# A two-layer streaming encoder on eight cores: later weight loads, two norms summed by TensorE, head statistics two chunks behind

**Profile.** One profiled execution on the slowest core, in us unless ns is written; L12 is line 12 of the kernel. 1 busy time (PEld: TensorE's weight loads), 2 busy tenths in 40 slices (PEclk: granted clock), 3 DMA queues, 4 the chain that ended last, 5 costly groups with the idle time before them and its releaser, 6 DMA issues.

```text
span 2168.8 us, 34696 instructions; the slowest of 8 cores (2161.9 to 2168.8 us)
## 1 busy us (share of the span) xinstructions
PE 1974.7 (91%) x11759; PEld 1008.3 (46%) x11759; DVE 883.1 (41%) x1751; ACT 767.9 (35%) x1585; POOL 301.8 (14%) x367
## 2 busy tenths in 40 slices
PE   0688999988999999999688799999799999999998
PEld 0345444434544444443245455554465555555544
DVE  1345342165465133227444244224645651243226
ACT  1565431044332243104565633103534322332113
POOL 1111100231000210122111200022300002100110
PEclk9989999999999999999888999999899999999999
DMA  8521544325433544436803053332164324433212
GB/s 173 102 40 21 81 76 78 64 34 90 77 62 71 93 78 78 78 68 160 157 4 67 3 95 60 71 57 44 32 117 92 64 46 86 79 67 71 51 38 88
DMA packets 39234, 157.96 MB, mean 73 GB/s; under 512 B 6280, under 2 KB 10760, under 8 KB 28552
## 3 DMA queue, kind: packets, MB, share of 16 engines
q0 software_dynamic: 22784, 129.15, 34.5%
q1 hardware_dynamic: 16280, 26.60, 4.2%
HBM read 273.86 MB, written 11.80 MB: 132 GB/s over the span
## 4 chain that ended last, share of the span: by engine, by line
PE 78%; DVE 6%; ACT 6%; issue 5%; POOL 2%; DMA 2%; ACTq 0%; DVEq 0%; SPq 0%; POOLq 0%
PE pb L927 21%; PE pb L937 21%; PE pb L991 8%; PE pb L961 8%; PE pb L969 7%; PE pb L814 3%; DVE nT L1182 2%; PE pb L953 2%; PE pb L917 2%; POOL rstd L1377 1%; DMA wr<-w_q 1%; DVE ad L1270 1%; ACT sq L1007 1%; PE pb L980 1%; PE pb L842 1%
## 5 line engine op out<-in xcount | busy, mean ns | idle before, releaser
L927 PE MATMUL pb<-nT,wr 128*128 128x512 bf16 (+1 forms) x2560 | 472.5, 348 | 0.2 <-ACT nT L1068 0.2
L937 PE MATMUL pb<-arena,wr 128*128 128x512 bf16 (+1 forms) x2560 | 471.9, 348 | 0.0
L927 PEld LDWEIGHTS pb<-nT,wr 128*128 128x128 bf16 x2560 | 229.1, 98 | 242.0 <-issue 0.5
L937 PEld LDWEIGHTS pb<-arena,wr 128*128 128x128 bf16 x2560 | 228.8, 98 | 241.9
L1251 DVE TENSOR_TENSOR arena<-ad 128x512 bf16<-128x512 f32 x320 | 191.6, 615 | 285.0 <-ACT ad L1117 285.0
L1117 ACT ACTIVATE ad<-pb 128x512 f32<-128x512 f32 x320 | 163.9, 532 | 300.0 <-PE pb L927 298.2
L1007 ACT ACTIVATE sq<-hT 128x512 bf16<-128x512 f32 (+1 forms) x203 | 112.9, 559 | 423.6 <-DVE hT L1262 349.7
L969 PE MATMUL pb<-nT,wr 128*128 128x512 bf16 (+1 forms) x960 | 193.6, 350 | 6.2 <-ACT arena L1145 6.2
L961 PE MATMUL pb<-wr,nT 128*128 128x384 bf16 x1088 | 184.5, 333 | 5.8 <-DVE nT L1182 5.8
L1260 DVE TENSOR_TENSOR tp<-pb,rstd 128x512 f32<-128x512 f32 (+1 forms) x80 | 48.9, 611 | 339.6 <-PE pb L937 339.3
L1377 POOL TENSOR_TENSOR rstd<-rstd,sq 128x512 f32<-128x512 f32 (+1 forms) x126 | 127.9, 1015 | 402.6 <-ACT sq L1007 397.6
(11 more groups left out here) (123 smaller groups left out, 1736.6 us busy)
## 6 DMA issues: line engine op xcount, KB each, us to landing
wr<-w POOLq DMA_DIRECT2D x64, 1024.0 KB, 8.8
wr<-w_v POOLq DMA_DIRECT2D x16, 768.0 KB, 7.7
wr<-w_u POOLq DMA_DIRECT2D x16, 768.0 KB, 7.0
wr<-w_x POOLq DMA_DIRECT2D x16, 768.0 KB, 6.9
hT<-xT SPq DMA_DIRECT2D x32, 256.0 KB, 8.7
wr<-w_g POOLq DMA_DIRECT2D x8, 1024.0 KB, 8.8
yT<-hT SPq DMA_DIRECT2D x32, 256.0 KB, 2.4
wr<-w_q POOLq DMA_DIRECT2D x4, 1024.0 KB, 13.6
```

What stands on the lines that cost most here:

```text
L927: ins = pe.matmul(out[:, 0:n], w[:, kc, f % 4 * 128:(f % 4 + 1) * 128], nT[:, kc, t0:t0 + n], start=(kc == 0), stop=(kc == 7))
L937: ins = pe.matmul(out[:, 0:n], w[:, f, :], hid[:, f, t0:t0 + n], start=(f == 0), stop=(f == 31))
```

**Old kernel.**

| | us |
|---|---|
| median of 3 runs | 2168.99 |
| lowest run | 2168.3 |
| the profiled execution's own time | 2169.92 |
| its span, slowest core (core 6) | 2168.8 |
| spans of the eight cores | 2161.9 to 2168.8 |

**Reference program.**

```python
def trunk(x, p, cache_k, cache_v, ...):
    h = x
    for i in range(2):                      # layer 0: attention, layer 1: gMLP
        n = rms_norm(h, g_mix[i])
        if i == 0:
            y, nk, nv = attention_mixer(n, ...)   # qkv = n @ w_qkv; q, k = rms_norm per head of 64;
                                                  # window 128, ALiBi, sinks; y = o @ w_o
        else:
            y, vr = gmlp_mixer(n, ...)            # z = gelu(n @ w_uv); v = rms_norm(v);
                                                  # s = tril(w_s) @ v + b_s; y = (u * s) @ w_out
        h = h + y
        n = rms_norm(h, g_ffn[i])
        h = h + jnp.square(jax.nn.relu(n @ ffn_w1[i])) @ ffn_w2[i]
        gate = jax.nn.sigmoid(rms_norm(h, g_ple[i]) @ ple_w_gate[i])
        h = h + gate * (p[i] @ ple_w_proj[i])
    return h, ...
```

**Modification.** It does three things. The six first weight loads are split: three before GpSimd's walk, then `cbias`, and the other three after the last sum of stage 0's norm of token group 1. For the phases `gn` (the norm ahead of the gMLP, built up in layer 0's gate) and `n0` of group 0 (a stage's first norm), GpSimd adds nothing: each of the eight squares goes into a slot of the ring and through its own ones matmul, eight of them accumulating in one PSUM bank. The head statistics of group 0 follow two chunks behind the projection instead of one, and that group's projections take five PSUM banks where they took three.

```diff
+def by_chunk(ph, gi):
+    return ph == "gn" or ph == "n0" and gi == 0
+
 def norm_tail(st, ph, gi, lag=0):
-    out = [[] for _ in range(lag)] + [[("nm", st, ph, gi), ("rs", st, ph, gi)]]
+    out = [[] for _ in range(lag)] + [([] if by_chunk(ph, gi) else [("nm", st, ph, gi)]) + [("rs", st, ph, gi)]]
...
 def qkv_bundles(st, gi, n, halo=False):
-    chunks = [("kp", st, gi, p) for p in range(2)]
-    tiles = [0] if halo else list(tiles_of(*groups_of(st)[gi]))
-    cost = 8 * max(n, 128)
-    for c in chunks:
-        out.append(([c + (0,)] + wait + [c + (1,)], cost))
-        wait = [("hb",) + c]
-    for t in tiles:
-        out.append(([("vp", st, gi, t)] + wait, 8 * 256))
-        wait = []
-    if not halo:
-        for c in range(8):
-            q = ("qp", st, gi, c)
-            out.append(([q + (0,)] + wait + [q + (1,)], cost))
-            wait = [("hb",) + q]
-    out.append((wait, 0))
+    lag = 2 if gi == 0 else 1
+    for c in [("kp", st, gi, p) for p in range(2)]:
+        out.append(([c + (0,), c + (1,)], 8 * n))
+        wait.append(("hb",) + c)
+    for t in tiles_of(*groups_of(st)[gi]):
+        out.append(([("vp", st, gi, t)] + wait[:1], 8 * 256))
+        wait = wait[1:]
+    for q in [("qp", st, gi, c) for c in range(8)]:
+        due = len(wait) - lag + 1
+        out.append(([q + (0,)] + wait[:max(due, 0)] + [q + (1,)], 8 * n))
+        wait = wait[max(due, 0):] + [("hb",) + q]
+    out += [([w], 512) for w in wait]
     return out
...
 def ple_bundles(st, l, gi, n, wait):
         if l == 0 and dc >= 1:
             steps.append(("sq", st, "gn", gi, dc - 1))
+        if l == 0 and dc >= 2:
+            steps.append(("nm", st, "gn", gi, dc - 2))
...
-    return out, [[("sq", st, "gn", gi, 7)], []] + norm_tail(st, "gn", gi) if l == 0 else []
+    if l == 1:
+        return out, []
+    tail = norm_tail(st, "gn", gi)
+    return out, [[("sq", st, "gn", gi, 7)], [("nm", st, "gn", gi, 6)], [("nm", st, "gn", gi, 7)] + tail[0]] + tail[1:]
...
 def stage_order(st):
-        out += [("sq", 0, "n0", 0, c) for c in range(8)]
+        for c in range(8):
+            out += [("sq", 0, "n0", 0, c), ("nm", 0, "n0", 0, c)]
...
             gates[4 + c].append(("sq", 1, "n0", 0, c))
+            gates[6 + c].append(("nm", 1, "n0", 0, c))
...
 # tabulate
-                take(s[:4], pool)
+                take(s[:4], [0, 1, 2, 6, 7] if s[2] == 0 else pool)
...
-            take(s, pool)
+            take(s, [0, 1, 2, 6, 7] if s[2] == 0 else pool)
...
 # pe_program, "nm"
-                pe.wait_ge(sus, SU[last])
-                pe.matmul(pb[b][:, 0:n], ones_d[:], sqr[(RING[last] - 1) % 3][:, 0:n], start=True, stop=True).then_inc(stat, 1)
+                sq = ("sq", st, ph, gi) + (chunk or (7,))
+                if chunk:
+                    pe.wait_ge(sqs, SQ[sq])
+                else:
+                    pe.wait_ge(sus, SU[sq])
+                pe.matmul(pb[b][:, 0:n], ones_d[:], sqr[(RING[sq] - 1) % 3][:, 0:n], start=chunk in ((), (0,)), stop=chunk in ((), (7,))).then_inc(stat, 1)
...
 # pool_program
-            if i == 3:
-                pool.dma_start(out=bias4[:], in_=cbias).then_inc(bl, 16)
-                for c in range(8):
-                    pool.wait_ge(xl[1][c], 16)
             pool.dma_start(out=wview(name, st, a, f), in_=src).then_inc(wl[i % NWB], 16)
-            if i == NWB - 1:
-                load_p(0, 0)
-
-        for i in range(NWB):
+
+        for i in range(3):
             load_block(i)
-        after = {}
+        pool.dma_start(out=bias4[:], in_=cbias).then_inc(bl, 16)
+
+        after = {("sq", 0, "n0", 1, 7): [3, 4, 5]}
...
         for s in ORDER:
-            if s[0] == "sq" and s[4] > 0:
+            if s[0] == "sq" and s[4] > 0 and not by_chunk(*s[2:4]):
...
             for i in after.pop(job, []):
                 load_block(i)
+                if i == NWB - 1:
+                    load_p(0, 0)
```

More of the change, by code:

```diff
@@ L416, in tabulate @@
             region = (2 if s[3] == "h" else s[3], s[2].startswith("pn"))
-            if s[4] == 0:
+            if by_chunk(*s[2:4]):
+                nring += 1
+                RING[s] = nring
+                RINGREL[nring] = ("nm",) + s[1:]
+            elif s[4] == 0:
                 ACCREL[s] = user.get(region)
@@ L423, in tabulate @@
                 RINGREL[nring] = s if s[4] < 7 else ("nm",) + s[1:4]
-            if s[4] == 7 and region[1]:
+            if s[4] == 7 and region[1] and not by_chunk(*s[2:4]):
                 user[region] = s
@@ L429, in tabulate @@
             bank = 5 if s[2] == "nh" else 3 if s[2] in ("n0", "fn0") else 3 + s[3]
-            take(("rs",) + s[1:4], [bank])
+            if len(s) == 4 or s[4] == 0:
+                take(("rs",) + s[1:4], [bank])
             STAT.mark(s)
@@ L786, in pe_program @@
             if k == "nm":
-                _, _, ph, gi = s
+                ph, gi = s[2:4]
                 n = span(st, gi)[1]
                 b, use = BANK["rs", st, ph, gi]
-                if use > 1:
+                chunk = s[4:]
+                if use > 1 and chunk in ((), (0,)):
                     pe.wait_ge(ev[b], use - 1)
-                last = ("sq", st, ph, gi, 7)
-                pe.wait_ge(sus, SU[last])
-                pe.matmul(pb[b][:, 0:n], ones_d[:], sqr[(RING[last] - 1) % 3][:, 0:n], start=True, stop=True).then_inc(stat, 1)
+                sq = ("sq", st, ph, gi) + (chunk or (7,))
[4 more added lines that the diff above has]
+                pe.matmul(pb[b][:, 0:n], ones_d[:], sqr[(RING[sq] - 1) % 3][:, 0:n], start=chunk in ((), (0,)), stop=chunk in ((), (7,))).then_inc(stat, 1)
             elif k in ("kp", "qp"):
@@ L1046, in act_program @@
                     act.wait_ge(hs, H["w2", st, int(ph[2]), c, gi])
-                if c == 0:
+                if c == 0 and not by_chunk(ph, gi):
                     if ph == "fn1" and st == NST - 1:
@@ L1073, in act_program @@
                 b, use = BANK[s]
-                act.wait_ge(stat, STAT["nm", st, ph, gi])
+                act.wait_ge(stat, STAT[("nm", st, ph, gi) + ((7,) if by_chunk(ph, gi) else ())])
                 act.activation(r, pb[b][:, 0:n], AF.Ln, bias=epsb[:], scale=1.0).then_inc(ev[b], 1)
```

**Effect.** The kernel now needs 1.4% less time.

The changed kernel takes 2139.13 us (median of 4 runs) where the kernel before, beside it, takes 2168.64: a ratio of 0.9863, 95% interval 0.9841 to 0.9886, so 29.5 us less, and within 2%. The profiled execution took 2139.82 us, its span 2138.7 us.

The account below looks back on a forecast made before the run. TensorE, busy 91% of the span, was taken as the bound, losing time only where it idles. From 2169 us: start -33, head statistics -6 and -4, clock +1.5, gate +2, giving 2130; 8 in 10 between 2118 and 2145.

Parts of the forecast that it names:

- The start: Before TensorE's first matmuls: moved sums and loads shrink the idle hole, second k chunk's square about 33 us earlier, at 37.0.
- Head statistics two chunks behind, with five banks: Projections, both stages: shorter waits for squares, statistics and banks; 6 us less in stage 1, 4 in stage 0.
- The clock: Stage 0: sparse work before the head statistics may leave the clock low at first, giving 1.5 us back.
- The gate: Gates' norms: 7 more matmuls per large group, 6 us, half hidden, less a GpSimd step each: net 2 us more.
- Late weights and shared banks: Stage 0: late w_o or FFN weights and attention's banks 6 and 7 stall away the gain, about 2172 us; no own chance.

**Why the prediction was right, and where it was not.**

The forecast was 2130 us, range 2118 to 2145, most likely within 2%; measured were 2139.13 us (before: 2168.64). Direction and class were right, the saving was 29.5 us where 38.6 were forecast, and two of its terms were wrong, in opposite directions: the head statistics cost about 17 us that the forecast did not have, and the gates gave about 9 us that it did not have either. That the sum still falls into the range is in part luck.

**Main cause.** The time falls because TensorE's idle start shrinks. The kernel before issued six weight loads ahead of GpSimd's own work and let the fourth wait for the second token group's x, until 47.5 us; GpSimd's sums for the first norm came only then, and the first matmul at 58.9 us. With the loads moved, the first projection starts at 20.3 us and group 1's at 81.3 where it was 118.7: 37.4 us, of which about 4 are the head statistics'. The place of the loads is enough for it: with the first norm given back to GpSimd the first q chunk still came at 41.4 us (77.6 before), and the two fastest runs took 2138.3 and 2139.5 us. TensorE's sums are not: with the six loads put back ahead and the sums left with TensorE that chunk came at 52.6 us, and the kernel took 2152.2 us.

**The start (forecast 33 us, right).** The forecast said that the hole does not close: ScalarE works in program order and stands in the halo's first square until that x lands at 36.4 us, so the second k chunk's square comes 33 us earlier. It started at 36.58 where it was 70.20, 33.6 us, and ScalarE's wait of 11.81 us for the halo's x is in the trace. With that x requested earlier, 7.3 us more went.

**Head statistics two chunks behind, with five banks (forecast 10 us less; the step that failed).** The forecast counted what the part does to group 0, and there the gain came: 3.9 us in stage 0 (group 1 begins at 81.26 us, and at 85.17 with this part undone), and 4.6 in stage 1 (39.2 to 34.6 us from the stage's first projection to the last statistics). It came from other waits than the forecast had it in stage 1: the six waits of 0.41 us went (the forecast counted seven), but of the 3 us that it took off the waits around the v tiles only 1.3 did (3.92 to 2.62 us).

What the forecast passed over is what the part does to the other groups, in two ways. The rewritten order moves group 1's statistics too. The old order put those of the first k chunk in the middle of the second; the new one puts them behind the first v tile. Group 1 has three banks, so its second v tile now waits for the whole chain (2.89 and 2.19 us in stage 0, 2.71 and 3.49 in stage 1), and the mean granted clock of the stretch (1 is 2.4 GHz, 0.5 is 1.2) was 0.69 in stage 0, where it had been 0.81. With only group 1's order put back the kernel took 2125.5 us: the slip costs 13.7 us.

And the five banks shift the turn of the three that the others share, so that in stage 1 the sample tokens' last q chunk sits in the bank that w_o takes next. That stretch takes 8.8 us where it took 5.1, 3.7 us more; with group 1's order put back it takes 9.9 us, against 5.1 with the whole part undone. So not all of group 0's 8.5 us reaches the end: with group 1's order right the kernel is only 4.8 us below the one without the part (6.3 us on the median of the profiled cores). The waits and the banks are read from the traces and the kernels; no run moved that chunk alone to another bank. As it was made the part lost 9 us, since without it the kernel took 2130.0 and 2130.5 us. The reading that would have caught both: for each group, write down which bank the next step needs and which step frees it, in the new order, for every caller of the changed function and every user of the ring of banks.

**The clock (forecast 1.5 us back in stage 0).** No run prices this term. From the second k chunk's statistics to the halo's projections the mean granted clock was 0.88 (0.94 before), and the stretch was still 5.0 us shorter (22.6 us where it was 27.7).

**The gate (forecast 2 us more; sign wrong).** The forecast priced seven more matmuls a group, half hidden by the 35.6 us that TensorE already waits in all gates, and left VectorE's durations as they were. But those matmuls fall into waits, and GpSimd's absence makes VectorE faster: its addition of two SBUF tensors took 932 ns beside GpSimd's sums and 692 ns without them, sixteen times in stage 0's gate, 3.8 us, and VectorE is what TensorE waits for. In layer 0's gate, over both stages, TensorE's waits ahead of the gate's matmuls fell from 25.8 to 6.8 us, while those ahead of the ones matmuls rose from 1.7 to 11.3 us: 9.4 us less in all. With the gate's norm given back to GpSimd the kernel took 2145.5 and 2148.3 us, 6 to 9 us more. The Trainium skill, "SBUF — State Buffer", section "SBUF: two separate sides", says that VectorE and GpSimd share one port pair, held for a whole instruction, and that VectorE needs it when it has two SBUF inputs and GpSimd reads SBUF. The trace agrees in both halves: the addition with two SBUF inputs ranged from 692 to 1533 ns and is 691 to 693 ns alone, and the product with one input in PSUM kept its 682 and 686 ns.

**Late weights and shared banks (the forecast's way to 2172 us).** Neither happened as it was told. No wait of TensorE for a weight load shows in attention or the FFN, and with group 1's order put back the loads run at a DMA share of 1.01 through the same stretch, which is 1.3 us longer than in the kernel before. TensorE's waits at the products with v and the transposes of stage 0's attention, which use banks 6 and 7, are 7.0 us in all where they were 6.9. The banks did cost time, but through the ring of three, as said.

**Sum.** Start 33.6, group 0's statistics 8.5, gates about 7, less 13.7 for group 1 and 3.7 for the sample tokens: about 32, where 29.5 were measured. The last 2 us were not taken apart.

**What to carry to other kernels.**

A load issued from a compute engine's queue, with a wait before it, holds all of that engine's work behind it: here GpSimd stood 37.2 us in such a wait. Look for the engine that stands in a DMA issue while others wait for its sums. When an order is rewritten for one case, check every caller of the function by its own bank count, for a bank that comes free one step later there bares the whole chain that frees it. Giving one group banks of its own also shifts the turn in which the others get theirs, so look at what takes the next bank after them. And before pricing work moved off GpSimd as matmuls added, look at what VectorE does beside it: its addition took 932 ns beside GpSimd's sums and 692 ns alone.

**What the runs showed of the hardware.**

- VectorE's 128x512 f32 addition of two SBUF tensors: 692 ns alone, up to 1533 ns beside GpSimd's sums of the same shape, which themselves took 1295 ns on the mean there (1144 to 1435 ns) and 1186 ns over the whole kernel before. The same engine's product with one input in PSUM: 682 and 686 ns, with and without.
- Waits of TensorE went here with more lost time than their own length. With 5.1 us of waits in group 1's v tiles the mean granted clock of the stretch, between its levels of 1.2 and 2.4 GHz, was 0.69 of full speed (0.81 in the kernel before, 0.76 with the old order put back), and TensorE was busy for 20.77 us with matmuls that had taken 16.17 (17.46 with the old order).
- Much shorter waits did it too. At the sample tokens, after waits of 0.89, 0.62 and 1.57 us, matmuls of 512 columns took 0.63 us for some 4 us and not 0.38, and the stretch took 9.9 us; where the last two of these waits were nothing and 0.37 us it stayed at full clock and took 5.1 us.
